# Expert stage written out on three engines, products of the high halves first, two-bit search, scatter in three parts

**Profiler page.** How to read it: one execution, slowest core, us unless ns; L and a number is a source line. 1 busy time by engine, 2 the same in 40 slices (tenths; PEclk the granted TensorE clock), 3 DMA queues, 4 the chain that set the end, 5 groups by cost and what they waited for, 6 DMA issues and landing times. The chain is left out here.

```text
span 3626.1 us, 63437 instructions
## 1 busy us (share of the span) xinstructions
PE 3187.4 (88%) x24739; PEld 3108.8 (86%) x24739; DVE 1708.3 (47%) x3202; ACT 1371.3 (38%) x2323; POOL 746.6 (21%) x485
## 2 busy tenths in 40 slices
PE   5999999789939999629999999999999999999970
PEld 5999999689937888629999999999999999999970
DVE  6100000367844665445555554555455554555436
ACT  6211111378833433204434344334344444444422
POOL 1555200244402222200010101011101101110016
PEclk9999999899979999759999999999999999999995
DMA  3334222466543333125656556655655565656635
GB/s 112 124 128 139 87 70 64 123 135 134 120 154 107 125 115 119 61 81 147 192 179 193 150 179 192 181 166 179 197 176 169 175 188 175 189 163 185 187 88 203
DMA packets 491122, 530.51 MB, mean 146 GB/s; under 512 B 77137, under 2 KB 454881, under 8 KB 486929
## 3 DMA queue, kind: packets, MB, share of 16 engines
q1 hardware_dynamic: 407264, 432.49, 39.0%
q0 software_dynamic: 81328, 86.25, 9.2%
q10 hardware_dynamic: 2304, 8.39, 0.6%
HBM read 440.06 MB, written 86.66 MB: 145 GB/s over the span
## 5 line engine op out<-in xcount | busy, mean ns | idle before, releaser
L100 PE MATMUL moe_sums<-moe_x_hi,moe_w_lo 128*128 128x258 f32 x3072 | 894.9, 291 | 56.4 <-DVE moe_x_lo L2110 43.0
L102 PE MATMUL moe_sums<-moe_x_hi,moe_w_hi 128*128 128x258 f32 x3072 | 882.8, 287 | 0.0
L101 PE MATMUL moe_sums<-moe_x_lo,moe_w_hi 128*128 128x258 f32 x3072 | 882.7, 287 | 0.0
L2094 DVE TENSOR_TENSOR moe_w_lo<-moe_stage,moe_w_hi 128x2048 fp32r<-128x2048 f32 (+1 forms) x320 | 653.2, 2075 | 369.4 <-ACT moe_w_hi L2037 361.7
L100 PEld LDWEIGHTS moe_sums<-moe_x_hi,moe_w_lo 128*128 128x128 f32 x3072 | 597.9, 195 | 59.4 <-issue 57.2
L2037 ACT ACTIVATE moe_w_hi<-moe_stage 128x2048 fp32r<-128x2048 f32 (+1 forms) x320 | 543.2, 1733 | 170.1 <-DMA moe_stage<-in_w_e_gate 76.5
L101 PEld LDWEIGHTS moe_sums<-moe_x_lo,moe_w_hi 128*128 128x128 f32 x3072 | 600.0, 195 | 0.0
L102 PEld LDWEIGHTS moe_sums<-moe_x_hi,moe_w_hi 128*128 128x128 f32 x3072 | 595.6, 194 | 0.0
L100 PE MATMUL moe_sums<-moe_h_hi,moe_w_lo 128*128 128x258 f32 x1536 | 444.3, 289 | 15.4 <-DVE moe_w_lo L2094 13.9
L102 PE MATMUL moe_sums<-moe_h_hi,moe_w_hi 128*128 128x258 f32 x1536 | 434.7, 283 | 0.0
L101 PE MATMUL moe_sums<-moe_h_lo,moe_w_hi 128*128 128x258 f32 x1536 | 434.2, 283 | 0.0
(11 more groups left out here) (219 smaller groups left out, 5666.6 us busy)
## 6 DMA issues: line engine op xcount, KB each, us to landing
moe_stage<-in_w_e_gate SPq DMA_DIRECT2D x96, 1024.0 KB, 7.4
moe_stage<-in_w_e_up SPq DMA_DIRECT2D x96, 1024.0 KB, 7.6
moe_stage<-in_w_e_down SPq DMA_DIRECT2D x128, 768.0 KB, 5.2
u_t<-inp_u_out SPq DMA_DIRECT2D x26, 1032.0 KB, 5.0
mrg_gate<-u_t SPq DMA_DIRECT2D x56, 256.0 KB, 3.2
inp_w_stage<-in_w_in SPq DMA_DIRECT2D x26, 512.0 KB, 6.1
mid_early_fold<-in_seq_dft POOLq DMA_DIRECT2D x24, 350.4 KB, 5.5
inp_x_in<-in_x SPq DMA_DIRECT2D x16, 512.0 KB, 3.6
```

What stands on the lines that cost most here:

```text
L100: pe.matmul(out, w_lo, x_hi, start=first, stop=False)
L101: pe.matmul(out, w_hi, x_lo, start=False, stop=False)
L102: return pe.matmul(out, w_hi, x_hi, start=False, stop=last)
L2094: dve.tensor_tensor(w_lo[:, s, :w], stage[:, s, :w], w_hi[:, s, :w].bitcast(F32), ALU.subtract).then_inc(w_lo_made, 1)
```

**Starting point.**

- time, median of 3 runs: 3632.92 us (3624.05 to 3640.22)
- profiled execution, time: 3627.86 us
- its span: 3626.1 us
- PE busy: 3187.4 us (88%)
- DVE busy: 1708.3 us (47%)
- ACT busy: 1371.3 us (38%)
- POOL busy: 746.6 us (21%)
- HBM traffic over the span: 145 GB/s

**Computes.**

```python
def expert_choice_moe(h, w_router, w_gate, w_up, w_down):
    B, L, _ = h.shape
    cap = CAPACITY_FACTOR * L // N_EXPERTS
    aff = jax.nn.softmax(jnp.einsum('bld,de->ble', h, w_router).astype(jnp.float32), axis=-1)
    g, idx = lax.top_k(jnp.swapaxes(aff, 1, 2), cap)
    bidx = jnp.arange(B)[:, None, None]
    xg = h[bidx, idx]
    a = jnp.einsum('becd,edf->becf', xg, w_gate)
    b = jnp.einsum('becd,edf->becf', xg, w_up)
    y = jnp.einsum('becf,efd->becd', jax.nn.silu(a) * b, w_down)
    y = y * g[..., None].astype(y.dtype)
    return jnp.zeros_like(h).at[bidx, idx].add(y)
```

**Modification.** The two blocks become one, with the choice's tiles and sums beside those of the experts, and the first weights are loaded ahead of the choice's constants. The search settles two bits in a step, with three trial values and 15 steps. On TensorE, ScalarE and VectorE all 16 experts are written out; SyncE and GpSimd keep their loops. For each product all matmuls with the weights' high halves come first, then those with the low halves, and each kind has its own wait. GpSimd makes the token fields, and issues the scatter-add of each third of an expert's rows when that third is ready. The stage that an earlier function runs clears its semaphores at its end.

```diff
                     if head_at(n - TURN_LAG):
                         probs_high(*head_at(n - TURN_LAG))
+        m.clear_semaphores()
...
 BITS = 30
+STEP_BITS = 2
+TRIALS = 2 ** STEP_BITS - 1
+SEARCH_STEPS = BITS // STEP_BITS
...
-def choose_tokens(nc, kept, dram):
...
-def experts(nc, kept, dram):
+def choose_and_run_experts(nc, kept, dram):
...
+        choice = m.psum("choice", [P, BANK])
+        ps_count = choice[:, :TRIALS * E].rearrange("p (c e) -> p c e", e=E)
+        ps_above = choice[:, :E]
+        ps_before = choice[:, P:P + T * E].rearrange("p (t e) -> p t e", e=E)
...
-        def each_expert(eng, body, alone=1):
+        def over_tiles(x):
+            return x.unsqueeze(1).to_broadcast(by_expert)
+
+        def each_expert(body):
+
+            for e in range(N_EXPERTS):
+                body(e, e >= 1, e + 1 < N_EXPERTS)
+
+        def each_expert_in_loop(eng, body):
 
             body(0, False, True)
-            with eng.Fori(1, N_EXPERTS - alone) as e:
+            with eng.Fori(1, N_EXPERTS - 1) as e:
                 body(e, True, True)
-            for e in range(N_EXPERTS - alone, N_EXPERTS):
-                body(e, True, e + 1 < N_EXPERTS)
+            body(N_EXPERTS - 1, True, False)
...
-                for q in range(ROUNDS):
-                    load(0, q, first=(q == 0))
+                load(0, 0, first=True)
+                sp.dma_start(before_in[:], dram["before"]).then_inc(choice_loaded, 16)
+                sp.dma_start(ids[:], dram["token_ids"].rearrange("p (t a) -> p t a", a=2)).then_inc(choice_loaded, 16)
+                sp.dma_start(slots_in[:], dram["slot_numbers"]).then_inc(choice_loaded, 16)
+                for q in range(1, ROUNDS):
+                    load(0, q, first=False)
...
+                def by_halves(out, unit, made, at, x_hi, x_lo, ks, first, last):
+                    if made:
+                        pe.wait_ge(w_hi_made, made)
+                    for n, k in enumerate(ks):
+                        w = w_hi[:, unit, at(n):at(n) + P]
+                        pe.matmul(out, w, x_lo[:, k, :], start=first and n == 0, stop=False)
+                        pe.matmul(out, w, x_hi[:, k, :], start=False, stop=False)
+                    if made:
+                        pe.wait_ge(w_lo_made, made)
+                    for n, k in enumerate(ks):
+                        end = pe.matmul(out, w_lo[:, unit, at(n):at(n) + P], x_hi[:, k, :], start=False,
+                                        stop=last and n == len(ks) - 1)
+                    return end
                 def gate_and_up(e, i, pair):
-
                     pe.wait_ge(x_lo_made, KD * (e + 1))
-                    pe.wait_ge(w_lo_made, 4 * (ROUNDS * e + i) + 2 * pair + 2)
                     for j in range(2):
                         if i == 0 and pair == 0:
@@ -1981,29 +1912,26 @@
                         pe.wait_ge(product_done, F_TILES * e + 4 * i + 2 * pair + j + 1)
                         for b in range(2):
-                            for k in range(KD):
-                                at = k * BLOCK_COLS + j * P
-                                last = three_pass(pe, sums[:, 2 * j + b, :CAP], w_hi[:, 2 * pair + b, at:at + P],
-                                                  w_lo[:, 2 * pair + b, at:at + P], x_hi[:, k, :], x_lo[:, k, :],
-                                                  k == 0, k == KD - 1)
+                            unit = 2 * pair + b
+                            made = 4 * (ROUNDS * e + i) + unit + 1 if j == 0 else None
+                            last = by_halves(sums[:, 2 * j + b, :CAP], unit, made, lambda k: k * BLOCK_COLS + j * P,
+                                             x_hi, x_lo, range(KD), True, True)
                         last.then_inc(hidden_done, 1)
                 def down(e, i, pair, following):
-                    pe.wait_ge(w_lo_made, 4 * (ROUNDS * e + UP_ROUNDS + i) + 2 * pair + 2)
                     pe.wait_ge(product_done, F_TILES * e + F_TILES - 1 + pair + 2)
                     for j in range(2):
                         d = 2 * pair + j
                         pe.wait_ge(y_copied, KD * e + 4 * i + d + 1)
-                        for f in range(F_TILES):
-                            if f % HALF_F == 0:
-                                pe.wait_ge(h_lo_made, F_TILES * e + f + HALF_F)
-                            at = (f % HALF_F) * BLOCK_COLS + j * P
-                            unit = 2 * pair + f // HALF_F
-                            last = three_pass(pe, sums[:, d, :CAP], w_hi[:, unit, at:at + P],
-                                              w_lo[:, unit, at:at + P], h_hi[:, f, :], h_lo[:, f, :],
-                                              f == 0, f == F_TILES - 1)
+                        for half in range(2):
+                            pe.wait_ge(h_lo_made, F_TILES * e + HALF_F * (half + 1))
+                            unit = 2 * pair + half
+                            made = 4 * (ROUNDS * e + UP_ROUNDS + i) + unit + 1 if j == 0 else None
+                            last = by_halves(sums[:, d, :CAP], unit, made, lambda f: f * BLOCK_COLS + j * P,
+                                             h_hi, h_lo, range(HALF_F * half, HALF_F * (half + 1)),
+                                             half == 0, half == 1)
                         last.then_inc(down_done, 1)
...
+                for step in range(SEARCH_STEPS):
+                    pe.wait_ge(mask_ready, step + 1)
+                    for t in range(T):
+                        last = pe.matmul(ps_count[:], ones[:], mask[:, :, t, :], start=(t == 0), stop=(t == T - 1))
+                    last.then_inc(counted, 1)
+
+                pe.wait_ge(mask_ready, SEARCH_STEPS + 1)
+                for t in range(T):
+                    pe.matmul(ps_above[:], ones[:], above[:, t, :], start=(t == 0), stop=(t == T - 1))
+                rank_among(equal).then_inc(ranked, 1)
+                pe.wait_ge(mask_ready, SEARCH_STEPS + 2)
+                rank_among(chosen).then_inc(ranked, 1)
...
-                each_expert(pe, body)
+                each_expert(body)
...
-                each_expert(act, body)
+                each_expert(body)
...
+                def search_step(step):
+                    dve.tensor_tensor(trial[:], found[:].unsqueeze(1).to_broadcast([P, TRIALS, E]), bits[:],
+                                      ALU.bitwise_or).then_inc(trial_ready, 1)
+                    dve.wait_ge(trial_ready, step + 1)
+                    dve.tensor_tensor(mask[:], all_affinity.unsqueeze(1).to_broadcast(by_trial),
+                                      trial[:].bitcast(F32).unsqueeze(2).to_broadcast(by_trial), ALU.is_ge
+                                      ).then_inc(mask_ready, 1)
+                    dve.tensor_scalar(bits[:], bits[:], STEP_BITS, None, ALU.logical_shift_right).then_inc(choice_set, 1)
+                    dve.wait_ge(counted, step + 1)
+                    dve.scalar_tensor_tensor(out=passed[:], in0=ps_count[:], scalar=CAP - 0.5, in1=bit_values[:],
+                                             op0=ALU.is_gt, op1=ALU.mult).then_inc(passed_ready, 1)
+                    dve.wait_ge(passed_ready, step + 1)
+                    dve.reduce_max(extra[:], passed[:].rearrange("p c e -> p e c"), AX.X).then_inc(extra_ready, 1)
+                    dve.tensor_scalar(bit_values[:], bit_values[:], 2.0 ** -STEP_BITS, None, ALU.mult).then_inc(choice_set, 1)
+                    dve.wait_ge(extra_ready, step + 1)
+                    dve.tensor_tensor(found[:], found[:], extra[:], ALU.bitwise_or).then_inc(found_ready, 1)
+                    dve.wait_ge(found_ready, step + 1)
+                    dve.wait_ge(choice_set, 2 * TRIALS + 2 + 2 * (step + 1))
...
+                for step in range(SEARCH_STEPS):
+                    search_step(step)
+                    if step == 0:
+                        dve.wait_ge(choice_loaded, 48)
+                        dve.tensor_copy(before[:], before_in[:])
+                        dve.tensor_copy(kept["slot_numbers"][:], slots_in[:])
+                rank_tokens()
+
                 dve.memset(ticks["dve"][:], 0.0).then_inc(product_done, 2)
+                dve.wait_ge(fields_step, 7)
...
-                each_expert(dve, body, alone=2)
+                each_expert(body)
...
-                def scatter(e, n):
-                    pool.wait_ge(y_scaled, 2 * S * (e + 1))
+                def scatter(e, s, n):
+                    pool.wait_ge(y_scaled, 2 * S * e + 2 * s + 2)
                     pool.wait_ge(token_out_set, e + 1)
-                    if not (isinstance(e, int) and e == 0):
+                    if s == 0 and not (isinstance(e, int) and e == 0):
 
                         pool.wait_ge(scattered, 16 * S * e)
                     tick(n)
-                    for s in range(S):
-                        pool.indirect_dma_start(dram["total"], bass.IndirectOffsetOnAxis(ap=token_out[:, s:s + 1], axis=0),
```

(118 more changed lines are left out.)

**Forecast.** TensorE was taken to bound the expert stage. The terms 69 + 5 + 25 + 5 + 10 + 5 - 2 = 117 us lead from 3632.9 to 3516 us, 8 times in 10 between 3482 and 3556 us.

**Outcome.** The kernel now needs 3.4% less time.

The changed kernel takes 3506.5 us (median of 4 runs, 3503.0 to 3510.7) against 3629.9 us before: a ratio of 0.966, with a 95% interval from 0.9641 to 0.968. That is 123 us less.

The account below looks back on a forecast made before the run.

Parts of the forecast that it names:

- where the loop turns round, TensorE stands still; written out it runs without the stop, 13 x (118.3 - 113.0) = 69 us: Expert stage: written-out code runs like experts 0 and 1 or a little better, without 4 to 5 us stops; 69 us less.
- The order of the matmuls, 5 us: Expert stage: high halves first takes most of 13.9 us of moe_w_lo waits, partly in the same stops; 5 us less.
- The search, 25 us: Search: 15 steps of about 2.75 us, 41 us, replace 30 steps taking 66.51 us; 25 us less.
- The first gather, 10 us: First gather: its 22.0 us wait shrinks because the weights' first loads will have landed before; about 10 us less.
- The casts moved away and the border between the blocks, 5 us: Around the search: 4.1 us of VectorE field casts move beside it and the border between two blocks falls away; 5 us less.
- the tail, 5 us: Kernel's end: the scatter in three parts lets the tail start some 5 us earlier.
- The additional clearing of semaphores: Extra semaphore clearing was claimed to cost about 2 us.
- The other side, late instruction fetches of the written-out code at 10 us an expert: Expert stage: late fetches beside the weights stop TensorE several times per expert; 3680 us; slower by over 0.5% had chance 0.05.

**Why the prediction held, and where its steps were wrong.**

The time forecast was 3516 us and 3506.5 us was measured. That the sum came out so near is partly luck. For the experts it had 74 us and 110.6 us were measured; for all the rest it had 43 us, and 12.3 us of the profiled span were measured. The two misses cancel, and the main term rested on half of the cause.

**The main cause.** The gain is that TensorE no longer stops at the border between two experts, and no longer runs at the slower clock behind the stop: in the expert stage 68 us of idle time and 42.5 us of busy time went away, the latter some 38 us by the clock (an estimate from the granted clock of both traces), together 110.6 of the 122.9 us by which the profiled span fell. That stop had two causes that ended at the same time, and either alone kept most of it. One was TensorE's own loop: with it alone put back into the changed kernel the time was 3567.7 us, 61 us more. The other was the scatter-add of an expert's rows in one burst, behind which the next expert's weights came late: with it alone put back the time was 3585.0 us, 78.5 us more, and ScalarE's waits for the gate weights rose from 6.7 to 68.1 us (76.5 us before the change). The Trainium skill, in DMA: Bandwidth & Descriptors, under "Issuing engines are not separate DMA queues", says that DMAs started by SyncE, ScalarE or GpSimd end up on the same 16 DMA engines and interleave; the traces agree: at the border of experts 1 and 2 the issue of a SyncE load took 8.13 us behind GpSimd's burst and 3.38 us without it. Taken away one at a time from the kernel before they gave almost nothing: 14 us (3608.7 against 3622.7) for the written-out experts, 19.5 us (3605.1 against 3624.6) for the scatter in parts. The stop lasts about as long as the longer of the two takes: in the kernel before with the burst taken away TensorE stood for 3.1 to 4.9 us where its loop turned, though its operands came at most 0.44 us after its last product; in the changed kernel with the burst put back they came 3.4 to 4.9 us after it; and with both, before the change, the stops were 2.6 to 5.1 us. The expert stage of each kernel, from its profile:

| loop on TensorE | scatter | order of matmuls | stage, us | busy | idle |
|---|---|---|---|---|---|
| yes | burst | old | 1876.8 | 1805.5 | 71.2 |
| no | burst | old | 1862.1 | 1800.4 | 61.7 |
| yes | parts | old | 1868.1 | 1797.4 | 70.7 |
| no | parts | old | 1796.3 | 1777.7 | 18.6 |
| yes | parts | new | 1827.5 | 1780.6 | 46.9 |
| no | burst | new | 1845.7 | 1787.8 | 57.9 |
| no | parts | new | 1766.2 | 1763.0 | 3.2 |

"Loop" is whether TensorE's experts are in a loop, "burst" that an expert's three scatters are issued together. The first three rows are the kernel before and edits of it, the last four the changed kernel and edits of it. In the old order the loop alone costs 71.8 us over the fourth row, the burst alone 65.8 us and both 80.5 us, nearer to the larger than to the sum of 137.6 us. The kernel before with both taken away and nothing else was not run, so this comparison takes it that the rest of the change does little to the expert stage.

**The step "where the loop turns round, TensorE stands still; written out it runs without the stop, 13 x (118.3 - 113.0) = 69 us".** This is the step that failed, in its cause and in its size. The cause was half of it: the profile named VectorE's moe_x_lo, the low halves of the next expert's tokens, for 43.0 us of waits, nearly all of them in these stops, and nothing for 13.4 us, and the prediction took the whole for the loop. The named wait was a real one: at 12 of the 13 borders at which the loop turned, moe_x_lo came 2.3 to 4.7 us after the last product. The loop's stop was hidden beneath it, and the scatter in parts, which the prediction priced only in the tail, was what removed the late data. The size was too small because the base of 113.4 us an expert, taken from experts 0 and 1, included the stop of 4.53 us at their end and the slow start of expert 0, whose first 9.2 us were granted 0.66: after the change an expert takes 1766.2 / 16 = 110.4 us. With the old order of matmuls kept, the loop and the burst together cost 80.5 us (1876.8 against 1796.3), not 69.

**The order of the matmuls, 5 us.** The waits it removes were read rightly and the term was mis-sized: with the old order alone put back the time was 3530.2 us, 24 us more. The prediction took part of the 13.9 us off, as lying in the stops at the borders, but none of the nine waits lies there: each comes 72 matmuls before an expert's end, ahead of its last two down products. And the waits grew. Before, the low halves of the weights were waited for 9 times, 13.9 us in all; in the kernel without the stops at the borders but with the old order the same wait came 14 times, 17.9 us in all, and TensorE was busy for another 14.7 us. Some 8.5 us of that are the slower clock, an estimate from the granted clock, and the rest is a cost that the prediction had no term for: at a granted clock of 1.00 an expert keeps TensorE busy for 110.7 to 110.9 us in the old order and 110.2 to 110.3 us in the new. That the stops at the borders had let VectorE catch up is the likely reason why the waits were shorter before, but no run shows it by itself. A wait's price in the old profile is what it cost next to the others, not what it would cost without them.

**The search, 25 us.** 6.3 us were measured. Its steady step takes 2.90 us (forecast 2.75). Most of the rest went to a new wait that the prediction did not look for, though the diff shows it: the small loads of the triangle and the slot numbers had been moved behind 4 MB of weights, and VectorE needs them after the first step, so it stood still for 13.55 us. The kernel before waited for the same loads too, for 3.45 us, but ahead of its search. With the small loads put first, the search took 47.8 us, 18.7 us less than before the change, and the kernel 3488.7 us.

**The first gather, 10 us.** Next to nothing was gained: the wait was 22.0 us before and 21.6 us after. The prediction took it for contention with the first weight loads, which were moved away. From the end of the last gather's issue to the first turned row it was 13.3 us with them alongside and 13.0 us without.

**The casts moved away and the border between the blocks, 5 us**, measured 4.9 us, with the gather's 0.4 us in it; **the tail, 5 us**, measured 4.1 us. The additional clearing of semaphores, forecast at 2 us, cannot be seen: between the last product of the middle stage, which clears them, and the first of the merge TensorE is idle for 38.50 us before and 38.34 us after. The search began 3.0 us later in the changed kernel's profile, and this looks like variation from run to run: the same kernel with only the small loads put first began it 4.9 us earlier, behind the same stages.

**The other side, late instruction fetches of the written-out code at 10 us an expert**, did not come: after the change TensorE is idle for 3.2 us in 1766.2 us.

**What to carry to other kernels.**

When a stall sits at the border of a loop, look for everything that ends there before pricing its removal: list for each border what the trace names and when each operand was ready, since of two causes that overlap each seems nearly worthless when it alone is taken away (14 and 19.5 us here), and only both together bring the gain. Do not take the name of a wait for its cause: compare the time at which the needed operand was ready with the time at which the engine went on. Spread indirect DMAs over the time in which their rows become ready instead of issuing them together, and put small loads that something waits for ahead of the large ones in the same queue. Write out the loop of the engine that sets the pace and leave the others: with ScalarE and VectorE in loops the kernel took 3506.0 us, the same as written out.

**What the runs showed of the hardware.**

With the experts in loops again in the changed kernel, TensorE stopped at each of the 13 turns of a loop body of some 950 matmuls, for 2.8 to 4.5 us and 3.6 us on average. At nine turns every operand was ready before it stopped, and these took 3.2 to 3.9 us. With ScalarE and VectorE alone in loops the kernel took 3506.0 us, so their loops cost nothing that shows. The Trainium skill, in Advanced Engine Details and Errata under "Control Flow Timing", gives an unconditional branch about 51 ns and a compare-and-branch about 108 ns; the stop measured here is on average over 30 times the longer of the two, so the branch by itself does not make it. What TensorE does in that time no run here shows.

A stop costs more than its length. Behind a stop of 4.53 us the next 4.4 us were granted 0.50 of the clock, 1.2 GHz, and behind one of 3.22 us the next 3.9 us were granted 0.56. Over the expert stage before the change, 71.2 us of idle time came with 42.5 us more busy time than after it, some 38 us of them by the clock. The length of a stop alone does not tell what follows: in the changed kernel with the old order of matmuls the granted clock was 0.57 for 4 us behind a stop of 1.78 us at 2065.83 us and stayed 1.00 behind one of 1.18 us at 1842.23 us, while with TensorE alone in its loop it stayed 1.00 for 4 us behind a stop of 3.55 us at 2896.08 us.
